# A third room for the further expert tiles' weights, and the router's logits ahead of the transposes

## The diff under test

The further tiles' weights go round three rooms; the third is the half of `h_room` in which h2 stood, cleared by GpSimd once the shared expert's up products are done. The order of ScalarE's first issues is tile 0, tile 2, tile 1. The 16 transposes of h2's first two token blocks, two in each step of the logits' loop, now come behind that loop. Some semaphores that were used once or in turn are joined (`mask_ready` and `ones_ready` to `onehot_ready`, `pos_filled` and `list_filled` to `routed_filled`).

```diff
-        more_w = [h_room[:, 0:SLOT_W], branches[:, 0:SLOT_W]]
+        more_w = [h_room[:, 0:SLOT_W], branches[:, 0:SLOT_W], h_room[:, SLOT_W:2 * SLOT_W]]
+        ROOMS = len(more_w)
...
-        more_landed = [lsem(f"more{i}_landed") for i in range(2)]
+        more_landed = [lsem(f"more{i}_landed") for i in range(ROOMS)]
...
                     if i:
                         do(eng.memset(ROWS_IN[i], 0.0), blank)
                     gather(i)
+                eng.wait_ge(sg_ready, 2 * NT)
+                do(eng.memset(more_w[2], 0.0), blank)
+                gather(X_RING)
                 do(eng.memset(more_w[1], 0.0), blank)
-                gather(X_RING)
                 eng.wait_ge(list_ready, 2)
...
                 def further(o):
                     e = eng.value_load(more_expert[0:1, o:o + 1], min_val=0, max_val=N_EXP)
-                    eng.dma_start(more_w[o % 2], weights[bass.ds(layer * N_CHUNKS + (C_EXP + SHARED) + e, 1), :, :]
-                                  .rearrange("l p n -> (l p) n"), cond=(e < N_EXP)).then_inc(more_landed[o % 2], 16)
+                    eng.dma_start(more_w[o % ROOMS], weights[bass.ds(layer * N_CHUNKS + (C_EXP + SHARED) + e, 1), :, :]
+                                  .rearrange("l p n -> (l p) n"), cond=(e < N_EXP)).then_inc(more_landed[o % ROOMS], 16)
 
                 def further_after(i):
-                    o = MORE.index(SEQ[i]) + 2 if SEQ[i] in MORE else N_MORE
+                    o = MORE.index(SEQ[i]) + ROOMS if SEQ[i] in MORE else N_MORE
                     if o < N_MORE:
                         further(o)
 
                 eng.wait_ge(more_ready, 1)
                 eng.wait_ge(blank, 2)
                 further(0)
-                eng.wait_ge(blank, X_RING + 2)
+                eng.wait_ge(blank, X_RING + ROOMS - 1)
+                further(2)
+                eng.wait_ge(blank, X_RING + ROOMS)
                 further(1)
                 turned(0)
...
                     if k == KD - 1:
                         mm.then_inc(lg_filled, 1)
-                    for t in range(2):
-                        b = (0, 6)[t]
+                for t in range(2):
+                    b = (0, 6)[t]
+                    for k in range(KD):
                         mm = eng.transpose(ps[:, b + k // 4, (k % 4) * P:(k % 4 + 1) * P], H2[:, k, t * P:(t + 1) * P], ident)
-                        if k == KD - 1:
-                            mm.then_inc(h2t_filled, 1)
+                    mm.then_inc(h2t_filled, 1)
...
-                            out.append((more_w[o % 2], more_landed[o % 2], 16 * (o // 2 + 1)))
+                            out.append((more_w[o % ROOMS], more_landed[o % ROOMS], 16 * (o // ROOMS + 1)))
```

More of the change, by code:

```diff
@@ L357, in program @@
         sq2_ready, sq2_summed, root2_ready = (lsem(n) for n in ("sq2_ready", "sq2_summed", "root2_ready"))
-        lg_filled, score_ready, mask_ready, pos_filled = (lsem(n) for n in ("lg_filled", "score_ready", "mask_ready", "pos_filled"))
+        lg_filled, score_ready, onehot_ready, routed_filled = (
+            lsem(n) for n in ("lg_filled", "score_ready", "onehot_ready", "routed_filled"))
         h2t_filled, h2t_ready, h2_written = (lsem(n) for n in ("h2t_filled", "h2t_ready", "h2_written"))
-        ones_ready, list_filled, list_ready, more_ready = (lsem(n) for n in ("ones_ready", "list_filled", "list_ready", "more_ready"))
+        list_ready, more_ready = lsem("list_ready"), lsem("more_ready")
         blank = lsem("blank")
-        more_landed = [lsem(f"more{i}_landed") for i in range(2)]
+        more_landed = [lsem(f"more{i}_landed") for i in range(ROOMS)]
         ring_landed = [lsem(f"ring{i}_landed") for i in range(W_RING)]
@@ L1194, in _ @@
                     do(eng.tensor_reduce(MASK[:, t, :], EQ[:, t * TOP_K:(t + 1) * TOP_K, :].rearrange("p k e -> p e k"),
-                                         AX, ALU.add), mask_ready)
+                                         AX, ALU.add), onehot_ready)
                 def selected(dst, src):
@@ L1208, in _ @@
                                             ALU.mult, ALU.mult))
-                eng.wait_ge(pos_filled, 1)
+                eng.wait_ge(routed_filled, 1)
                 pos = ps[:, 4, 0:NT * N_EXP].rearrange("p (t e) -> p t e", t=NT)
@@ L1249, in _ @@
                 do(eng.tensor_tensor(ONE_C[:, :, 1, :], ONE_C[:, :, 1, :], SEL_W[:, :, None].to_broadcast([P, n, PAIRS]),
-                                     ALU.mult), ones_ready)
+                                     ALU.mult), onehot_ready)
                 eng.wait_ge(h2_written, 16 * NT)
@@ L1257, in _ @@
                 do(eng.tensor_copy(more_expert[:, :], EID), more_ready)
-                eng.wait_ge(list_filled, 1)
+                eng.wait_ge(routed_filled, 2)
                 lists = ps[:, 5, 0:2 * PAIRS].rearrange("p (x c) -> p x c", x=2)
@@ L1850, in _ @@
                 shared_up(0)
-                eng.wait_ge(mask_ready, NT)
+                eng.wait_ge(onehot_ready, NT)
                 eng.wait_ge(score_ready, 1)
@@ L1859, in _ @@
                     mm = eng.matmul(ps[:, 4, NT * N_EXP:(NT + 1) * N_EXP], ones, MASK[:, x, :], start=(x == 0), stop=(x == NT - 1))
-                mm.then_inc(pos_filled, 1)
+                mm.then_inc(routed_filled, 1)
                 shared_turn(0)
@@ L1865, in _ @@
                 shared_up(2)
-                eng.wait_ge(ones_ready, 1)
+                eng.wait_ge(onehot_ready, NT + 1)
                 for i in range(NT * TOP_K):
@@ L1869, in _ @@
                                     start=(i == 0), stop=(i == NT * TOP_K - 1))
-                mm.then_inc(list_filled, 1)
+                mm.then_inc(routed_filled, 1)
                 shared_down(1)
```

## What the kernel has to compute

```python
def moe(h, P, l):
    hf = h.reshape(b * t, d)                       # 384 x 1024
    scores = jax.nn.sigmoid(jnp.dot(hf, P['router_w'][l]).astype(jnp.float32))
    _, idx = lax.top_k(scores + P['router_bias'][l].astype(jnp.float32), TOP_K)     # 6 of 64
    sel = jnp.take_along_axis(scores, idx, axis=-1)
    wts = sel / jnp.sum(sel, axis=-1, keepdims=True) * ROUTED_SCALE
    combine = jnp.sum(jax.nn.one_hot(idx, N_EXPERTS, dtype=jnp.float32) * wts[..., None], axis=1).astype(h.dtype)
    hid = jax.nn.silu(jnp.einsum('nd,edf->nef', hf, P['exp_gate'][l])) * jnp.einsum('nd,edf->nef', hf, P['exp_up'][l])
    routed = jnp.einsum('nef,efd->nd', hid * combine[..., None], P['exp_down'][l])
    shared = jnp.dot(jax.nn.silu(jnp.dot(hf, P['sh_gate'][l])) * jnp.dot(hf, P['sh_up'][l]), P['sh_down'][l])
    return (routed + shared).reshape(b, t, d)
```

## The kernel as it stood

| | us |
|---|---|
| median of three runs | 2735.43 |
| lowest, highest | 2725.89, 2737.41 |
| the profiled execution's own time | 2730.46 |
| its span | 2728.3 |
| TensorE matmul busy | 2368.3 (87%) |
| VectorE, ScalarE, GpSimd busy | 1164.1, 692.4, 344.8 |
| share of TensorE in the chain that ended last | 73% |
| share of DMA in that chain | 9% |
| mean granted TensorE clock | 0.933 of full speed |

### One profiled run, no edit

One profiled execution on the slowest core, in us unless ns is written; L12 is line 12 of the kernel. 1 busy time (PEld: TensorE's weight loads), 2 busy tenths in 40 slices (PEclk: granted clock), 3 DMA queues, 4 the chain that ended last, 5 costly groups with the idle time before them and its releaser, 6 DMA issues.

```text
span 2728.3 us, 48903 instructions
## 1 busy us (share of the span) xinstructions
PE 2368.3 (87%) x20210; PEld 1725.2 (63%) x20210; DVE 1164.1 (43%) x1902; ACT 692.4 (25%) x1210; POOL 344.8 (13%) x386
## 2 busy tenths in 40 slices
PE   6999888888997869999469998888889988999992
PEld 2994587766886635555228945877768876554551
DVE  1455556455334412222514555565553344222224
ACT  1313343322123212222013233433221231221210
POOL 0000022220000212222000000222200002222220
PEclk9999999998998879999788999999989988999996
DMA  6233200000325379989453332000003253898974
GB/s 263 110 116 134 100 2 6 2 2 25 122 109 208 121 275 338 345 339 357 170 217 116 116 125 109 2 6 2 2 24 129 103 209 132 324 351 307 348 267 169
DMA packets 67684, 423.20 MB, mean 155 GB/s; under 512 B 23680, under 2 KB 26496, under 8 KB 36992
## 3 DMA queue, kind: packets, MB, share of 16 engines
q1 hardware_dynamic: 35920, 367.22, 35.0%
q0 software_dynamic: 28800, 37.83, 4.2%
q10 hardware_dynamic: 2736, 14.94, 1.3%
HBM read 531.31 MB, written 57.93 MB: 216 GB/s over the span
## 4 chain that ended last, share of the span: by engine, by line
PE 73%; DVE 12%; DMA 9%; issue 3%; ACT 2%; POOL 0%; ACTq 0%; SPq 0%; DVEq 0%; POOLq 0%
PE ps L1323 46%; PE ps L1908 11%; PE ps L1931 6%; DMA y_rows<-arena,mat 4%; PE ps L1895 3%; DMA slot<-weights 2%; PE ps L1332 2%; DVE arena L1302 2%; PE ps L1827 2%; DMA h_room<-weights 1%; DVE arena L1064 1%; DVE W_lo L426 1%; PE ps L1846 1%; DVE arena L1148 1%; PE ps L1475 1%
## 5 line engine op out<-in xcount | busy, mean ns | idle before, releaser
L1323 PE MATMUL ps<-arena 64*64 64x64 f32 (+5 forms) x8704 | 458.5, 243 | 85.7 <-POOL arena L508 20.3
L1323 PEld LDWEIGHTS ps<-arena 64*64 64x64 f32 (+3 forms) x8704 | 392.7, 147 | 145.1 <-issue 56.1
L1908 PE MATMUL ps<-arena 128*64 128x256 f32 x1408 | 273.5, 393 | 35.7 <-DMA h_room<-weights 17.7
L1323 PE MATMUL ps<-H_hi,W_lo 128*128 128x384 f32 x768 | 270.6, 352 | 22.8 <-DVE H_lo L868 16.1
L1323 PE MATMUL ps<-H_lo,W_hi 128*128 128x384 f32 x768 | 264.0, 344 | 0.0
L1323 PE MATMUL ps<-H_hi,W_hi 128*128 128x384 f32 x768 | 263.9, 344 | 0.0
L1908 PEld LDWEIGHTS ps<-arena 128*64 128x64 f32 x1408 | 157.9, 141 | 113.5 <-issue 36.0
L420 ACT ACTIVATE W_hi<-slot 128x3072 fp32r<-128x3072 f32 x44 | 121.9, 2771 | 383.6 <-DMA slot<-weights 171.3
L508 POOL TENSOR_TENSOR arena<-arena,con 128x256 f32<-128x256 f32 x144 | 108.1, 751 | 814.1 <-ACT arena L694 565.3
L426 DVE TENSOR_TENSOR W_lo<-slot,W_hi 128x3072 fp32r<-128x3072 f32 x44 | 147.8, 3359 | 147.4 <-ACT W_hi L420 147.2
L1286 DVE SCALAR_TENSOR_TENSOR mat<-mat,ps 128x128 f32<-128x128 f32 x100 | 34.7, 347 | 356.6 <-ACT mat L818 356.5
(11 more groups left out here) (263 smaller groups left out, 3710.5 us busy)
## 6 DMA issues: line engine op xcount, KB each, us to landing
slot<-weights SPq DMA_DIRECT2D x128, 1536.0 KB, 6.7
arena<-weights SPq DMA_DIRECT2D x88, 1536.0 KB, 9.7
h_room<-weights ACTq DMA_DIRECT2D x36, 1536.0 KB
branches<-weights ACTq DMA_DIRECT2D x36, 1536.0 KB
arena<-y_rows SPq DMA_DIRECT2D x8, 1536.0 KB, 17.6
slot<-y_rows SPq DMA_DIRECT2D x4, 1536.0 KB, 8.1
mat<-params SPq DMA_DIRECT2D x2, 1664.0 KB, 14.6
h_rows<-arena ACTq DMA_DIRECT2D x6, 512.0 KB, 2.6
```

The lines of the kernel that those rows point to most:

```text
L1323: mm = eng.matmul(*args, **kw)
L1908: mm = eng.matmul(ps[o, 2 + i % 2, 0:256], XT[:, i % 2, k, o], w[h][0][:, k * 256:(k + 1) * 256], start=(k == 0), stop=(k == KD - 1))
```

## Timing with the edit

New time over old: 0.9889, so faster.

| | before | after |
|---|---|---|
| median | 2732.97 us (4 runs, 2725.89 to 2737.41) | 2701.68 us (4 runs, 2697.85 to 2707.14) |
| ratio, 95% interval | | 0.9889 (0.9860 to 0.9919) |
| span of the profiled execution | 2728.3 us | 2695.8 us |
| mean granted TensorE clock | 0.933 | 0.935 |

The kernel is 31 us faster, 1.1%, where 19 us were forecast. The page of the changed kernel: the span, the busy time of the engines, the costliest group of the expert matmuls with its idle time and what ended it, VectorE's copy of half a result, and the further tiles' issues.

What follows compares the result with a forecast made beforehand. TensorE sets the expert loop's pace, 6.75 us a pair, wherever weights are there in time. Waits and slow clock -24, left standing +3, price +4, logits -2: -19, so 2716 us, 2704 to 2728 in 8 of 10 cases.

Steps and rivals of the forecast that it cites:

- So only the first layer can gain much: Expert loops: of the further tiles' transfers seven are real, five in the first layer and two in the second.
- The sum: Whole kernel: -24 + 3 + 4 - 2 = -19 us, so 2716 us.
- Real tiles: First layer's expert loop: 19.6 us of waits for the third and fourth tiles plus 4.7 us of slow clock, 24 us.
- the 3 us: First layer's expert loop: part of the waits left standing, as the DMA engines carry the same bytes in less time.
- the DMA engines allow it: First layer's expert loop: earlier tile transfers fit, as the DMA share is 0.09 in 980 to 990.
- The price: Ahead of both expert loops: third MEMSET, 2.67 us, and gather start the first pair 4.8 us later; about 2 reach the end per layer.
- The logits ahead of the transposes: Logits' loop: transposes come behind as a block; TensorE saves only its 1.1 us wait for ScalarE, per layer.
- The strongest way to the other side: Expert loop: second tile lands late, pairs 2 and 3 wait 12 us each, late scatters stall more: 2750 us; slower 0.04.
- the other half of that forecast: Late in the expert loop: scatters stall more, part of the slower case of 2750 us.

## Review

### Why the prediction was wrong

The main cause of the 31 us is that TensorE no longer waits for the further tiles' weights in the expert loop: with three rooms and the old loop of logits the kernel was already 28 us faster than before (ratio 0.9897, 0.9868 to 0.9927). That has two parts. Real transfers start a pair earlier, which is worth about 17 us by the traces: the pairs with real tiles became 26 us shorter, and the third room makes the way to pair 0 of the two layers 9 to 10 us longer. And ScalarE issues the tiles that do not exist a pair earlier too, which is worth 10 to 12 us. Two kernels show it. With two rooms and the absent tiles neither issued nor waited for, the kernel was 11 us faster than the kernel before (0.9961, 0.9937 to 0.9985). With three rooms, the new order and only the absent tiles issued late again, it was 18 us faster than the kernel before (0.9933, 0.9904 to 0.9962), 12 us less than the changed kernel. The prediction had the first part and missed the second.

- **"So only the first layer can gain much"** is the step that failed. It rested on counting real transfers, five in the first layer and two in the second, which is right. But a skipped transfer still raises its semaphore when ScalarE issues it, and TensorE waits for that. With two rooms the issue can come only after ScalarE has copied out the result of the pair two further tiles back, so of three consecutive pairs with a further tile the third waited 0.9 to 1.2 us every time, and up to 6.3 us where that copy was held by a late scatter (GpSimd's indirect DMA of result rows): 26.3 us in the trace before, in both layers together. The sum put these waits at nothing, and left the second layer about 1 us slower (2 us of price, 1.1 us for the logits). It became 12.5 us shorter in the traces: its loop (pair 0 to pair 49) fell from 355.9 to 341.1 us, with a head 2.3 us longer. The first layer's pairs 8 to 49 fell from 291.9 to 286.2. The rows were in the trace before: waits for weights of 0.9 us in the second layer, right behind issues of 0.09 us that carried nothing.
- **Real tiles: 24 us of waits and slow clock in the first layer, 3 of them left standing.** Nearly right. Pairs 2 to 7, in which both waits lay, became 19.1 us shorter, where 21 were forecast; 1 us of it is pair 7's, whose tile was absent. The 13.15 and 6.44 us waits are gone, and the clock stays up: the 32 matmuls that had taken 5.45 us behind the first wait are not slowed any more. But the 3 us were left for the wrong reason: no wait for weights stands there. The loop ran into a scatter that wasn't done, 3.25 us, with a granted clock of 0.50 from 988 to 995 us behind it. And the share of 0.09 on which "the DMA engines allow it" rested (980 to 990 us, right behind the 13.15 us wait) did not last: in the changed kernel the share is 1.02 and 1.01 from 970 to 990 us.
- **The price: GpSimd's clearing of the third room and a gather ahead of the second tile's issue start the first pair 4.8 us later, of which about 2 us per layer reach the end.** Right. A third room makes pair 0's hidden transpose 4.3 to 5.8 us later, by comparing kernels with two and three rooms and the same loop of logits. One pair on, since the second pair had waited for its weights anyway, 1.7 us are left on average (-0.4 to +3.1 over two layers and two orders).
- **The logits ahead of the transposes: 1.1 us per layer.** Too small by the traces. That counted only TensorE's one wait for ScalarE. The heads (from ScalarE's first scaling of h2 to pair 0) became 2.3 and 2.0 us shorter with two rooms and 3.8 and 3.2 us with three, and TensorE's clock rose from its lower to its upper level earlier as well (below). With the order changed alone the kernel was 5.2 us faster, with an interval from 0.3 to 10, which does not exclude the 2.2 us of the forecast.
- **The strongest way to the other side, the second tile landing late,** did not come: no wait for weights at all stands in the changed kernel's loops. Late scatters, the other half of that forecast, did come; the 3.25 us above are one of them, and the kernel was 31 us faster all the same.
- All else in the program, the same instructions in both, took 7 us more in the trace after. The stretch between the layers took 886.6 to 897.5 us in six kernels' traces, with the kernel before the lowest, so that difference is put down to variation between executions; a cause in the kernel isn't ruled out. The joined semaphores were not tried alone.

By the Trainium skill, page "DMA: Bandwidth & Descriptors", section "Issuing engines are not separate DMA queues", DMAs issued by ScalarE, SyncE and GpSimd run on the same 16 DMA engines and interleave. The traces agree: the scatter behind the 3.25 us, issued on GpSimd's queue at 968.87, landed 19.2 us later, against a median of 10.8 us of this kernel's scatters, while the DMA share was 1.01 and weights from SyncE's and ScalarE's queues were on their way. In the changed kernel VectorE's copies wait 181.6 us for scatters in 50 waits, in the kernel before 75.4 us in 24: this is what the loop runs into next.

What stays open is how the 10 to 12 us divide between the regular waits and the late scatters. In the trace before, twelve regular waits of 0.9 to 1.2 us add up to 11.6 us, and the three behind late scatters to 14.7 us. But in the changed kernel's trace TensorE waits 13.9 us for late scatters by the other way, VectorE's copy. By these two traces the regular waits would be nearly all of the gain; the late scatters fall at different pairs in each trace, and single loops of two-room kernels with the same loop code differ by 7 us in the second layer (355.9 and 348.5 us), so this is not shown.

### What to carry to other kernels

A transfer that is skipped by a condition (issues of 0.09 us here, which moved nothing) can still cost the one who waits: its semaphore comes when the issuing engine gets to it, so count its place in that engine's order like that of a real one. When a wait is put down to a DMA, look at the issue ahead of it: if the waiter starts 0.2 us after an issue, look at what held the issuing engine; here that was the thing to shift. A deeper ring buys slack against everything ahead of the issue, not only against the transfer time. And a low DMA share right behind a stall is no room to count on (0.09 here, 1.01 at the same place once the stall was gone).

### What the runs showed of the hardware that was not expected

TensorE's granted clock stayed at 0.50, the 1.2 GHz level, for 12.6 to 20.0 us after TensorE had entered the loop of logits from an idle 6.9 us, although it was busy without a gap for the first 10 us and more in every trace. Windows of 4 us of the kernel before, first fence, and of the changed one, second fence (length, busy PE, PEld, DVE, ACT, POOL, granted clock, DMA share, GB/s):

```profile
890.00:894.00 4.00, 4.00 (x22) 4.00 (x21) 0.00 (x0) 0.00 (x0) 0.00 (x0) 0.50 0.00 0
894.00:898.00 4.00, 2.89 (x15) 2.49 (x15) 2.51 (x12) 2.38 (x3) 0.00 (x0) 0.50 0.25 104
898.00:902.00 4.00, 4.00 (x15) 3.34 (x15) 3.86 (x5) 2.31 (x2) 0.00 (x0) 0.71 0.71 289
```

```profile
891.00:895.00 4.00, 4.00 (x21) 4.00 (x21) 0.81 (x4) 0.33 (x1) 0.00 (x0) 0.50 0.00 0
895.00:899.00 4.00, 3.95 (x26) 3.53 (x25) 3.73 (x11) 2.78 (x3) 0.00 (x0) 0.92 0.39 162
```

Without the wait of 1.1 us for ScalarE inside the stretch the clock rose at about 896 us instead of 900; TensorE had entered the stretch 1.15 us later than in the kernel before, so it rose some 6 us sooner in the work. With three rooms and the old loop, which has that wait, it was still 0.50 up to 904 us, 20 us after the start at 884. Over both layers of the six kernels it rose 18.3 to 20.0 us after the start with the old loop and 12.6 to 15.1 us after it with the new one. Whether the wait or the changed mix of matmuls and transposes makes the difference, no run separates. What ran behind was shorter: the eight transposes of the third token block took 1.09 us instead of 1.97, and the 32 products of the shared expert behind them 7.07 us instead of 8.24. With the 1.1 us wait that is gone, this is about the order's gain of 2.9 us in this stretch.
